# Last four attention bodies of a transformer step as one pipeline of 14 visits of two units, with four probability buffers and 8 warm-up products

## The edit

Three things change. Bodies 4 to 7 become one run of 24 units in 14 visits. In a visit TensorE does a larger piece of projection (10 or 11 tiles while the A queries are projected, then parts of the wo strips), the scores of two units, the values of one to three earlier units, and the turns of the two units of the visit before. ScalarE and VectorE go over the same units in the same visits. The run holds its probabilities in four buffers, of which two are parts of `z_prep`. Strips 2 and 3 of wo (numbered `wo(1, 0)` and `wo(1, 1)`) are begun inside the run; they gather in two banks of their own, and 12 tiles of them or more are multiplied around the end of attention. Of the 16 warm-up products at the start of the program (8 of 144 columns, 8 of 72) 8 of 72 columns are left.

```diff
+        s_buf += [z_prep[:, 0:2, 0:T_P], z_prep[:, 2:4, 0:T_P]]
...
+        def run_scored(v):
+            return (2 * v, 2 * v + 1) if 0 <= v < 12 else ()
+        def run_outputs(v):
+            group, part = divmod(v - 2, 3)
+            return [group * 6 + u for u in ((0, 1), (2,), (3, 4, 5))[part]] if v >= 2 else []
+        def s_slot(U, u):
+            return (U + u) % 4 if isinstance(U, int) and U >= RUN0 else u % 2
+        def wo_bank(j, s):
+            return (bank_m, bank_s[1])[s] if isinstance(j, int) and j == 1 else None
...
+            def last_bodies():                                   # TensorE
...
+                def piece(v):
+                    j, k = divmod(v, 3)
+                    if v < 9:
+                        a, b = (0, 11, 22, 32)[k:k + 2]
+                        for s in range(2):
+                            lo, hi = max(a - 16 * s, 0), min(b - 16 * s, 16)
+                            if lo < hi:
+                                strip(phase["a"], j, s, h_rhs, part=(lo, hi))
+                    elif v == 9:
+                        pe.wait_ge(olo_rdy, 10)
+                        wo(0, 0, 0, 8).then_inc(part_used, 1)
+                    elif v == 10:
+                        wo(0, 1, 0, 8).then_inc(part_used, 1)
+                    elif v == 11:
+                        pe.wait_ge(olo_rdy, 12)
+                        wo(0, 0, 8, 12)
+                        wo(0, 1, 8, 12)
+                    elif v == 12:
+                        pe.wait_ge(olo_rdy, 14)
+                        wo(0, 0, 12, 14)
+                        wo(0, 1, 12, 14)
+                        wo(1, 0, 0, 5)
+                    else:
+                        wo(1, 0, 5, 8)
...
+                for v in range(14):
+                    piece(v)
...
+                    for g in run_scored(v):
+                        sc(g)
...
+                    for g in run_outputs(v):
+                        pv(g)
+                    for g in run_scored(v - 1):
+                        tp(g)
+                    if run_sums(v):
+                        m, body, p = run_sums(v)
+                        set_sums(m, a_squares(body, p), False, (p,))
+                wo(1, 1, 0, 3)
+                pe.wait_ge(olo_rdy, 16)
+                wo(0, 0, 14, 16)
+                wo(0, 1, 14, 16)
+                wo(1, 1, 3, 8)
+                wo(1, 0, 8, 16)
+                wo(1, 1, 8, 16)
...
-            for i in range(16):
-                n = NT // 2 if i < 8 else NT // 4
-                pe.matmul(bank_m[:, 0:n], warm[:, i % 2 * P:(i % 2 + 1) * P], warm[:, 0:n], start=True, stop=True)
+            for i in range(8):
+                pe.matmul(bank_m[:, 0:NT // 4], warm[:, 0:P], warm[:, 0:NT // 4], start=True, stop=True)
...
+            def last_bodies():                                   # VectorE
...
+                for v in range(12):
+                    j, k = divmod(v, 3)
+                    g0, g1 = run_scored(v)
+                    if k == 0 and j:
+                        scales(MISC_A0 + 2 * j, 0, j + 4)
+                    smax(*unit(g0))
+                    if k == 1 and j:
+                        scales(MISC_A0 + 1 + 2 * j, 1, j + 4)
+                    smax(*unit(g1))
+                    if k < 2 and j:
+                        out_lo(j + 3, k, run_tile(j + 3, k))
+                    if k and j < 3:
+                        whole(j, k - 1)
+                    inverse(*unit(g0))
+                    if k == 0 and j:
+                        part(2 * j + 1, 1)
+                    if k == 2 and j < 3:
+                        part(2 * j + 2, 1)
+                    if k == 2 and j == 3:
+                        split((phase["wo"], 1, 1), (0,))
+                    inverse(*unit(g1))
...
```

More of the change, by code:

```diff
@@ L395, in scale_no @@
             return b + 1 if kind == "cb" else b * 2 + (p - 4)
+        PAIR_TILE = {"c": 11, "b": 6}
+        phase = {p.name: p for p in phases if p.name not in ("up", "down")}
         def set_squares(b, which):
@@ L509, in _, with wo_loads @@
                     wo = w_out[0]
-                    with sp.Fori(0, ph.strips // 2) as j:
+                    def wo_loads(j, ph=ph):
                         for s in range(2):
@@ L526, in _ @@
                                          wo[r:r + 5 * P, col].rearrange("(k p) n -> p k n", p=P)).then_inc(ld_wo[s], 16)
+                    wo_loads(0)
+                    wo_loads(1)
+                    sp.wait_ge(lo_rdy, split_no(ph, 1, 0, 1))
+                    with sp.Fori(2, ph.strips // 2) as j:
+                        wo_loads(j)
         WO_LOADS = 7
@@ L531, in _, with products @@
         def _(pe):
-            def products(ph, j, s, rhs, ks, n, first_k, last_k, when=None):
+            def products(ph, j, s, rhs, ks, n, first_k, last_k, when=None, bank=None):
                 for k in ks:
@@ L665, in out_v, with attention @@
                 mm.then_inc(pv_done, 1)
-            def attention(kind, body, turn, piece, sums, paired=False):
+            def attention(body, turn, piece, sums):
                 U, pr = body * 6, body * 2
[L671 to L674, removed]
+                kt, v = [kt_c, kt_b], [v_c, v_b]
                 def sc(u):
@@ L695, in pv @@
                     out_v(U + u, r, pr + p, v[p])
[L697 to L738, removed]
+                piece(0)
@@ new lines, in attention @@
+                turn_rows(turn, z_v, T_P)
+                sc(0)
+                sc(1)
+                turn_rows(turn + 1, kt_c, T_P + PAST)
+                piece(1)
+                sc(2)
+                sc(3)
+                tp(0)
+                tp(1)
+                piece(2)
+                sc(4)
+                sc(5)
+                tp(2)
+                tp(3)
+                for u in range(3):
+                    pv(u)
+                piece(3)
+                tp(4)
+                tp(5)
@@ new lines, in attention, with wo, when, sc @@
+                set_sums(*sums)
+                for u in range(3, 6):
+                    pv(u)
+            def last_bodies():
+                order = [11, 12, 13, 14, 15, 8, 9, 10, 6, 7, 0, 3, 1, 4, 2, 5]
+                def wo(j, s, first, last):
+                    ph, ks = phase["wo"], order[first:last]
+                    n, bank = strip_no(ph, j, s), wo_bank(j, s)
+                    if first == 0:
+                        if bank is None:
+                            pe.wait_ge(evac, n - 1)
+                        elif s == 0:
+                            pe.wait_ge(m_free, MISC_END)
+                        else:
+                            pe.wait_ge(s_add, 8 * 6)
+                        pe.wait_ge(lo_rdy, split_no(ph, j, s, 0))
+                    def when(k):
+                        if k == order[8]:
+                            pe.wait_ge(lo_rdy, split_no(ph, j, s, 1))
+                    mm = products(ph, j, s, o_rhs, ks, n, order[0], order[-1], when, bank)
+                    if last == 16:
+                        mm.then_inc(used, 1)
+                    return mm
+                def piece(v):
[20 more added lines that the diff above has]
+                        wo(1, 0, 0, 5)
+                    else:
+                        wo(1, 0, 5, 8)
+                def sc(g):
+                    body, u = 4 + g // 6, g % 6
+                    p, r = divmod(u, 3)
+                    if r == 0:
+                        pe.wait_ge(qn_rdy, body * 2 + (p + 1))
+                    if g == 0:
+                        pe.wait_ge(qk_rdy, body + (KEY_NORMS + 1))
+                    if g == 2:
+                        pe.wait_ge(kc_rdy, body + 1)
+                    kt = (kt_c, kt_b)[p] if body == 4 else kt_a[:, p, :]
+                    scores(RUN0 + g, r, g % 2, q_n[p], kt, True)
+                def tp(g):
+                    turn_p(RUN0 + g, g % 3, g % 2, s_slot(RUN0, g))
+                def pv(g):
+                    body, u = 4 + g // 6, g % 6
+                    p, r = divmod(u, 3)
+                    if g == 0:
+                        pe.wait_ge(m_free, MISC_A0 + 1)
+                        pe.wait_ge(vc_ld, body * 16 + 16)
+                    out_v(RUN0 + g, r, body * 2 + p, (v_c, v_b)[p] if body == 4 else v_a[:, :, p * P:(p + 1) * P])
+                for v in range(14):
+                    piece(v)
+                    if v == 0:
+                        pe.wait_ge(evac, phase["a"].n0)
+                        turn_rows(MISC_A0, z_v, T_P)
+                    for g in run_scored(v):
+                        sc(g)
+                    if v == 0:
+                        turn_rows(MISC_A0 + 1, kt_c, T_P + PAST)
+                    for g in run_outputs(v):
[12 more added lines that the diff above has]
+                wo(1, 1, 8, 16)
+                with pe.Fori(2, phase["wo"].strips // 2) as j:
+                    wo(j, 0, 0, 16)
+                    wo(j, 1, 0, 16)
@@ L915, in cb_body @@
                         pe.wait_ge(evac, i * 4 + ph.n0)
```

(148 more changed lines are left out.)

81 lines of the change are left out of this document (35 added, 46 removed).

## What the kernel has to compute

```python
x = x + 0.5 * swiglu_ffn(x, ...)                     # ffn 1
h = rmsnorm(x, g)
z = h @ w_in          # queries, keys, values of groups A, B, C; index queries of A
# A: 12 heads, 4 key heads: the keys that the index scores select, T5 bias
# B: 10 heads, 2 key heads: band of 2 chunks back, T5 bias, sinks
# C: 10 heads: band of 8 chunks back, clipped relative bias
def attend(q, k, v, bias, mask, sinks):
    s = einsum(q, k) * ATTN_SCALE + bias
    s = where(mask, s, NEG)
    p = softmax(s)                                   # with a sink term for B
    return einsum(p, v)
x = x + concat([oa, ob, oc]) @ w_out                 # mixer output
x = x + 0.5 * swiglu_ffn(x, ...)                     # ffn 2
```

## Where the time went without the edit

| what | value |
|---|---|
| time, median of 3 (lowest to highest) | 2126.76 us (2126.59 to 2127.61) |
| the profiled execution's own time | 2126.69 us |
| its span | 2125.1 us |
| TensorE busy | 2113.4 us, 99% |
| VectorE busy | 1166.5 us, 55% |
| ScalarE busy | 864.7 us, 41% |
| mean granted clock | 0.999 |

### One profiled run, no edit

The page is one execution under the profiler, slowest core; times in us unless marked ns, Lnnn a source line. Parts: engine busy times, 40 slices in busy tenths (PEclk is TensorE's granted clock), DMA queues, the critical chain, the costliest instruction groups (busy, mean ns, idle before and its releaser), DMA issues. The chain is left out here.

```text
span 2125.1 us, 42825 instructions
## 1 busy us (share of the span) xinstructions
PE 2113.4 (99%) x15991; PEld 2077.6 (98%) x15991; DVE 1166.5 (55%) x1803; ACT 864.7 (41%) x1347; POOL 86.5 (4%) x128
## 2 busy tenths in 40 slices
PE   9999999999999999999999999999999999999999
PEld 8999999999999999999987899999999999999999
DVE  6555445554455556587777665555445554455543
ACT  6333333333333344335657544333333333333333
POOL 1000000000000000022332000000000000000000
PEclk9999999999999999999999999999999999999999
DMA  7665665565656556656564356665665565666564
GB/s 213 165 169 157 167 172 158 163 169 156 172 160 167 158 156 176 169 141 150 144 141 100 109 164 168 167 168 155 167 171 160 159 166 161 166 169 166 155 172 132
DMA packets 681997, 339.91 MB, mean 160 GB/s; under 512 B 59203, under 2 KB 679085, under 8 KB 681880
## 3 DMA queue, kind: packets, MB, share of 16 engines
q1 hardware_dynamic: 673816, 329.38, 57.8%
q0 software_dynamic: 2944, 7.47, 1.5%
q10 hardware_dynamic: 5184, 2.39, 0.4%
HBM read 334.46 MB, written 5.30 MB: 160 GB/s over the span
## 5 line engine op out<-in xcount | busy, mean ns | idle before, releaser
L540 PE MATMUL bank<-h_hi,w_hi 128*128 128x288 f32 x3344 | 995.3, 298 | 0.1
L541 PE MATMUL bank<-h_lo,w_hi 128*128 128x288 f32 x3344 | 986.5, 295 | 0.0
L542 PE MATMUL bank<-h_hi,w_lo 128*128 128x288 f32 x3344 | 983.3, 294 | 0.0
L1348 DVE TENSOR_TENSOR w_lo<-raw,w_hi 128x1024 fp32r<-128x1024 f32 (+2 forms) x642 | 738.0, 1190 | 257.6 <-ACT w_hi L1021 256.7
L1021 ACT ACTIVATE w_hi<-raw 128x1024 fp32r<-128x1024 f32 (+2 forms) x640 | 624.1, 1022 | 296.7 <-PE bank L542 267.3
L540 PEld LDWEIGHTS bank<-h_hi,w_hi 128*128 128x128 f32 x3344 | 626.6, 187 | 4.6 <-issue 3.3
L542 PEld LDWEIGHTS bank<-h_hi,w_lo 128*128 128x128 f32 x3344 | 629.8, 188 | 0.0
L541 PEld LDWEIGHTS bank<-h_lo,w_hi 128*128 128x128 f32 x3344 | 627.9, 188 | 0.1
L540 PE MATMUL bank<-gu_hi,w_hi 128*128 128x288 f32 x1376 | 408.1, 297 | 0.0
L541 PE MATMUL bank<-gu_lo,w_hi 128*128 128x288 f32 x1376 | 406.6, 296 | 0.0
L542 PE MATMUL bank<-gu_hi,w_lo 128*128 128x288 f32 x1376 | 406.5, 295 | 0.0
(11 more groups left out here) (229 smaller groups left out, 1006.5 us busy)
## 6 DMA issues: line engine op xcount, KB each, us to landing
raw<-in_w_ffn_gate SPq DMA_DIRECT2D x172, 512.0 KB, 4.9
raw<-in_w_ffn_up SPq DMA_DIRECT2D x172, 512.0 KB, 5.0
raw<-in_w_ffn_down SPq DMA_DIRECT2D x96, 512.0 KB, 4.1
raw<-in_w_in SPq DMA_DIRECT2D x74, 512.0 KB, 4.9
raw<-in_w_ffn_down SPq DMA_DIRECT2D x64, 384.0 KB, 4.7
raw<-in_w_ffn_down SPq DMA_DIRECT2D x32, 448.0 KB, 4.9
raw<-in_w_out SPq DMA_DIRECT2D x64, 96.0 KB, 2.7
raw<-in_w_out SPq DMA_DIRECT2D x32, 160.0 KB, 3.2
```

The source lines that it names most:

```text
L540: pe.matmul(out, w_hi[b][:, k, :], hi, start=(k == first_k), stop=False)
L541: pe.matmul(out, w_hi[b][:, k, :], lo, start=False, stop=False)
L542: mm = pe.matmul(out, w_lo[b][:, k, :], hi, start=False, stop=(k == last_k))
L1348: dve.tensor_tensor(w_lo[b][:, k, :], raw[b][:, k, :], w_hi[b][:, k, :].bitcast(F32), ALU.subtract)\
```

## Measured

The edit hardly moved the run time (-0.15%).

| what | before | after |
|---|---|---|
| time, median of 20 runs (lowest to highest) | 2126.85 us (2124.59 to 2129.35) | 2123.39 us (2120.45 to 2126.14) |
| the profiled execution's own time | 2126.69 us | 2123.82 us |
| its span | 2125.1 us | 2122.3 us |
| TensorE busy | 2113.4 us | 2105.8 us |

The ratio is 0.9985, with a 95% interval from 0.9979 to 0.9991: the kernel is faster by 0.15%, 3.5 us. That is less than half of the 9 us that were forecast, and 2123.39 us lies 0.9 us above the upper end of the range, 2122.5.

The account below looks back on a forecast made before the run. TensorE was taken to bound the kernel, busy 93.0 of 98.0 us in the changed stretch. Gains of 10.7 - 2.5 + 0.6, about 9 us, gave 2117.8 us, range 2113.8 to 2122.5.

Parts of the forecast that it names:

- Pairing the units: Attention of bodies 4 to 7: fewer breaks between products and attention, about 2.7 us a body from pairing, 10.7 us together.
- new waits in attention: In the changed attention stretch: VectorE's same work must fit in about 88 us, over 80% busy; new waits put at 2.5 us.
- two paired bodies 17.9 us: Bodies 6 and 7: their attention takes 22.2 us, against 17.9 if paired, a gain of 4.3 us.
- all on TensorE's path: Bodies 4 to 7: the whole 10.7 us saved by pairing was claimed to lie on TensorE's path.
- 0.6 us back from the warm-up: Program start: about 1.2 of 1.96 us of warm-up products go; first products still await the weight's low part, so 0.6 returns.
- The strongest way to the other side: Attention visits: VectorE's chain outlasts a visit, TensorE waits over 1 us in each of 14, early wo strips delayed; about 2131 us.

## Afterwards

### Why the prediction missed

**What changed the time.** The kernel became 3.5 us faster (2126.85 to 2123.39 us). Two parts make it up. The attention run gives 5 to 6 us, where the forecast had 8.2 for it: in the traces the stretch from the last values of body 3 to the end of the program fell from 1027.8 to 1021.6 us, and with the attention run alone changed and the 16 warm-up products kept, the kernel took 2121.45 us, 5.2 us less than before. What keeps it from more is the chain that refills the weight buffers behind attention: 4.3 us of products that were done ahead of its time came back as a wait of 4.2 us. The start probably takes part of the gain back: with 8 warm-up products the changed kernel's trace is 3.45 us late when attention begins, and its median is 1.9 us above that with 16, with intervals that overlap.

**Pairing the units.** The forecast read 10.7 us of TensorE time from paired and unpaired bodies, less 2.5 us of new waits in attention, 8.2 in all. The direction held and the size was too small. The stretch from the values of body 3, the last body ahead of the changed run, to the last o_lo (the low part of the attention output) fell by 6.55 us (100.05 to 93.50) and held 11 tiles more, 4.3 us of products: 10.9 us in all, with the new waits of 1.2 and 1.1 us inside the run already paid. The waits were as forecast (2.3 for 2.5), in place of 4.3 us of waits in the kernel before, so the term for pairing was 2.5 us too small. A slip in the sum goes the other way: it gave two paired bodies 17.9 us without a reason, where twice its own 9.3 is 18.6; with 18.6 the term would have been 0.7 smaller still. VectorE is busy 84% of the stretch and holds TensorE up no more than by these waits.

**The step that failed first: "all on TensorE's path".** (Strips of the output projection are counted from one: `wo(0, 0)` and `wo(0, 1)` are strips 1 and 2, `wo(1, 0)` and `wo(1, 1)` strips 3 and 4, and strip 5 is the first of the next pair; two strips are held at a time.) The sum took every microsecond saved on TensorE for one of the kernel. Behind attention the end hangs on another chain: last o_lo, last two tiles of strip 1, split of strip 3's second half, load of strip 5 into the buffer that this frees, its two splits, 14.6 us in all. Before, TensorE had 36 tiles left for that time (two of each of strips 1 and 2, and all 32 of strips 3 and 4), and it did not wait there. The change does 11 of these ahead, so TensorE ran dry at 1204.6 us and waited 4.2 us; what was gained by working ahead came back as a wait. The part of the gain that stays is the 6.55 us by which the o_lo comes sooner, less 0.3 us: the rest of the program took 928.1 us where it took 927.8. Two runs bear it out. With the 11 tiles put back behind the o_lo the wait fell to 0.3 us and the kernel took 2122.32 us, no slower than 2123.39; from the values of body 3 to the end its trace took 1021.75 us against 1021.6. With each strip of the output projection loaded by two transfers in place of seven the wait fell to 2.9 us and the kernel took 2119.27 us (five executions); 1.3 us of that gain are the shorter wait, the rest is not traced to it. The first of these runs also speaks against VectorE and ScalarE being late in themselves. A third buffer for the loads, which might shorten the chain itself, was not tried.

**The step that failed second: 0.6 us back from the warm-up.** It was read as time of TensorE alone. TensorE did start its first products 0.76 us sooner (14.06 against 14.82 us); the warm-up products themselves fell by 0.9 us (1.96 to 1.06), where the forecast had 1.2. But what it waits for at about 36 us, the sums of squares, stands behind ScalarE's split of the third strip of the first FFN, which stands behind its landing: 8.75 us from the split's start to TensorE's, in both traces (27.55 to 36.30, and 29.53 to 38.29 us). Whatever TensorE gains ahead of that is waited away as long as the strip lands no sooner. ScalarE's split of the third strip, before and after:

```profile
27.55 2.01 ACT L1021 ACTIVATE w_hi<-raw 128x1024 fp32r<-128x1024 f32 x2 [3.42 <-DMA raw<-in_w_ffn_gate]
```

```profile
29.53 2.01 ACT L1092 ACTIVATE w_hi<-raw 128x1024 fp32r<-128x1024 f32 x2 [6.15 <-DMA raw<-in_w_ffn_gate]
```

In the changed kernel's trace the strip came 2 us later on top, the wait grew from 0.4 to 2.9 us, and the clock fell behind it. The end of the wait in the timeline:

```profile
38.29 1.46 PE L630 MATMUL bank<-sumsq,mean_d 128*128 128x128 f32 x6 [2.87 <-DVE sumsq L1677]
```

and, in busy time by engine, clock, DMA share and GB/s as above:

```profile
39.00:41.00 2.00, 2.00 (x8) 1.82 (x8) 1.97 (x3) 1.44 (x2) 0.00 (x0) 0.50 0.00 1
41.00:43.00 2.00, 2.00 (x14) 2.00 (x13) 1.29 (x3) 0.88 (x2) 0.00 (x0) 0.73 0.48 136
```

8 and 14 products are counted where 18 were before in each of these. The share of the warm-up in the strip's late landing is not settled. Six kernels with 8 warm-up products were traced, the changed one and five variants. In three of them TensorE waits 2.0 to 2.9 us for the sums of squares and the values of body 3 stand at 1100.2 to 1100.7 us; in the other three it waits 0.9 us or not at all and they stand at 1097.1 to 1098.2 us. The two traces with 16 products have 1097.3 and 1097.7 us. So the late start is not in every execution with 8 products. The warm-up's change alone, in the kernel before, took 2127.47 against 2126.66 us, inside the interval of no change. Holding back the fourth strip's load until the third had landed gave 8.2 us from the third's issue to its split in one trace and 6.8 in another, where it is 8.1 in the changed kernel and 6.7 before: it settles nothing. GpSimd's copies of the caches, which also start sooner with fewer warm-up products (21.3 against 22.1 us), were not tested. What is shown is that the 0.6 us did not come, not that fewer products always cost 1.9.

**The strongest way to the other side**, VectorE's chain longer than a visit, did not come: the two waits for VectorE sum to 2.3 us over 14 visits. Read ahead of the change, the trace of the kernel before would have shown the limit:

```profile
1210.50 2.36 DVE L1348 TENSOR_TENSOR w_lo<-raw,w_hi 128x1024 fp32r<-128x1024 f32 x2 [0.91 <-ACT w_hi L1021]
```

The first half of strip 5's w_lo was ready at about 1211.7 us (its two splits take 2.36 us from 1210.50 us on), 14.4 us behind the last o_lo at 1197.32, against 36 tiles of remaining work, 14.1 us at 0.131 us a product. At full clock there was next to nothing to spare. In this trace the low clock behind the o_lo made TensorE's own work about 1.7 us longer; in the variant with 8 warm-up products, at full clock there, it just did not wait. With 11 of these tiles done ahead, 25 are left, 9.8 us, and a wait of about 4.5 us could have been read off; 4.2 came. The Trainium skill, Perfetto Trace Analysis (Optimization Strategy), says to find the gaps of the engine in question, what they wait for, and how those dependencies could start sooner; the gap here did not exist yet, and only the margin showed it.

### What to carry to other kernels

When work is moved ahead of a point that frees buffers, count what the engine has left behind that point against the chain that refills the buffers; the longer of the two decides. Here working ahead on strips that sit in the same two buffers only moved the wait. A late wait that vanishes is worth its time only if the next load can start sooner as well. Ahead of a wait that hangs on a transfer, shorter filler gave no gain here that a measurement shows.

### What was not expected of the hardware

The clock did not answer to equal waits in the same way. The changed kernel with 16 warm-up products and the changed kernel with its fourth weight load held back until the third had landed both wait 1.39 us for the same probabilities, in the same place. The first goes on at a clock of 1.00, the second does not (the two stretches of each that follow the wait; first the one with 16 warm-up products):

```profile
1188.00:1190.00 2.00, 2.00 (x22) 1.81 (x21) 0.00 (x0) 0.32 (x2) 0.00 (x0) 1.00 0.00 0
1190.00:1192.00 2.00, 2.00 (x25) 1.92 (x22) 0.76 (x2) 0.41 (x1) 0.00 (x0) 1.00 0.03 8
```

and the one with the load held back:

```profile
1188.00:1190.00 2.00, 1.70 (x11) 1.68 (x12) 0.53 (x2) 0.32 (x2) 0.00 (x0) 0.70 0.00 0
1190.00:1192.00 2.00, 2.00 (x16) 1.72 (x17) 0.00 (x0) 0.00 (x0) 0.00 (x0) 0.50 0.00 0
```

Its last o_lo comes 95.4 us behind the values of body 3, where the other's comes after 93.8: 1.6 us for a fall of the clock to 0.50, that is from 2.4 to 1.2 GHz. The kernel before and its variant with 8 warm-up products are a second such pair. Both wait 1.0 us for the last o_lo; from 1199 to 1201 us the clock is 0.50 in the first and 1.00 in the second, and from the values of body 3 to the end the first takes 1027.8 us, the second 1027.0. Such falls may well be part of why the executions of one kernel spread over 5 us (2120.45 to 2126.14): of the changed kernel's 20 the two slowest have a mean granted clock of 0.996, the two fastest 0.999 and 0.998, and 0.001 of the span is 2.1 us.

The seven transfers of a strip of the output projection take the issuing queue from 1198.16 to 1203.38 us, and the last of them lands 3 us later. The Trainium skill, Perfetto Trace Analysis (What "DMA-bound" means), says that such slices of the issuing engine are the making of the descriptors and not the movement of the data. This trace agrees: ScalarE, which waits for the data, starts at 1206.46 us, 3.1 us behind the end of the last slice.
